# Expert retrieval with 112 pair sums, one-hot products on GpSimd and one softmax normalisation for all heads

## The diff under test

The 16 best pairs are looked for in two rectangles of the 16 x 16 table: rows 0 to 3 with all 16 columns, and rows 4 to 15 with columns 0 to 3, 112 pairs in all. A pair's row and column are worked out from its place in this list by shifts, maxima and sums. VectorE makes the one-hot comparison for both sides in one operation; GpSimd multiplies it by the keys' names and adds the 16 products in four halving steps. ScalarE writes the exponentials straight into `picks`, and they are summed and normalised once, behind the last head. The loops over the heads are written out, and the tiles between the engines have two buffers. On GpSimd the split of head i+1 stands ahead of the naming of head i.

```diff
--- before.py
+++ after.py
@@ -1479,6 +1479,10 @@
 TG = 8
 
 
+RECT = ((0, 4, TOPK, 0), (4, TOPK, 4, 4 * TOPK))
+KC = 4 * TOPK + (TOPK - 4) * 4
+
+
 def top16(nc, dve, values, spare, best, index):
 
     for c in range(NC):
@@ -1501,7 +1505,7 @@
 
     nc, d = k.nc, k.dram
     order = [(("proj", s), s) for s in range(2)] + [(("score", s), 2 + s) for s in range(2)]
-    K2 = TOPK * TOPK
+    R = NC * TOPK
     with ExitStack() as ctx:
         sb, sem = k.stage(ctx, f"top{layer}")
         slots = Slots(sem, order)
@@ -1509,20 +1513,27 @@
         whi, wlo = sb("w_hi", [P, 2, KT, P], F32R), sb("w_lo", [P, 2, KT, P], F32R)
         hi_ready, w_split = [sem(f"w{s}_hi_ready") for s in range(2)], [sem(f"w{s}_split") for s in range(2)]
         q = sb("q", [P, 2, T])
-        score, spare = sb("score", [P, 2, NC, NK]), sb("spare", [P, NC, K2])
+        score, spare = sb("score", [P, 2, NC, NK]), sb("spare", [P, NC, NK])
         best, index = sb("best", [P, 2, NC, TOPK]), sb("index", [P, 2, NC, TOPK], U32)
-        comb = sb("comb", [P, NC, K2])
+        comb = sb("comb", [P, NC, KC])
         cv, ci = sb("cv", [P, NC, TOPK]), sb("ci", [P, NC, TOPK], U32)
-        place = sb("place", [P, 2, NC, TOPK], U32)
-        placef, indexf = sb("placef", [P, 2, NC, TOPK]), sb("indexf", [P, 2, NC, TOPK])
-        hit = sb("hit", [P, NC * TOPK, TOPK])
-        out = sb("out", [P, 3, NC, TOPK])
-        total = sb("total", [P, NC])
+        shifted = sb("shifted", [P, 2, R], U32)
+        found = sb("found", [P, 3, R])
+        indexf = sb("indexf", [P, 2, 2, R])
+        centred = sb("centred", [P, 2, R])
+        place, bound = sb("place", [P, 2, R]), sb("bound", [P, 2, R])
+        hit = sb("hit", [P, 2, 2, R, TOPK])
+        total = sb("total", [P, NC * PH])
         w_loaded, k_loaded = [sem(f"w{s}_loaded") for s in range(2)], [sem(f"keys{s}_loaded") for s in range(2)]
         w_free, q_ready, score_ready, score_free = sem("w_free"), sem("q_ready"), sem("score_ready"), sem("score_free")
-        score_seen, seen, centred, powered = sem("scores_copied"), sem("scores_seen"), sem("centred"), sem("exp_ready")
+        score_seen, listed, centre_ready, powered = sem("scores_copied"), sem("listed"), sem("centred"), sem("exp_ready")
+        named = sem("experts_named")
         ps = k.ps
         block = ctx.enter_context(nc.Block())
+
+        def of_head(n, i):
+
+            return picks[:, :, n, i * TOPK:(i + 1) * TOPK]
 
         @block.sync
         def _(sp):
@@ -1558,10 +1569,8 @@
 
         @block.scalar
         def _(act):
-            act.sem_inc(slots.free[0], 1)
-            act.sem_inc(slots.free[1], 1)
-            act.sem_inc(slots.free[2], 1)
-            act.sem_inc(slots.free[3], 1)
+            for s in range(NSLOT):
+                act.sem_inc(slots.free[s], 1)
             act.sem_inc(score_seen, 2)
 
             def scores(i):
@@ -1586,19 +1595,19 @@
                     act.sem_inc(score_seen, 1)
 
             def power(i):
-                act.wait_ge(centred, i + 1)
-                nc.scalar.activation(out[:, 2], out[:, 2], ACT.Exp).then_inc(powered, 1)
-
+                act.wait_ge(centre_ready, i + 1)
+                nc.scalar.activation(of_head(2, i), centred[:, i % 2].rearrange("p (c r) -> p c r", r=TOPK), ACT.Exp
+                                     ).then_inc(powered, 1)
 
             scores(0)
-            with act.Fori(0, PH - 1) as i:
-                scores(i + 1)
+            for i in range(PH):
+                if i + 1 < PH:
+                    scores(i + 1)
                 power(i)
-            power(PH - 1)
 
         @block.gpsimd
         def _(pool):
-            with pool.Fori(0, PH) as i:
+            def split_weights_of(i):
                 for s in range(2):
                     pool.wait_ge(hi_ready[s], i + 1)
                     nc.gpsimd.tensor_tensor(wlo[:, s].rearrange("p k n -> p (k n)"),
@@ -1606,49 +1615,81 @@
                                             whi[:, s].rearrange("p k n -> p (k n)").bitcast(F32), ALU.subtract
                                             ).then_inc(w_split[s], 1)
 
+            def name(i):
+
+                pool.wait_ge(listed, i + 1)
+                for s in range(2):
+                    h4 = hit[:, i % 2, s].rearrange("p (c r) a -> p c r a", c=NC)
+                    names = bcast(indexf[:, i % 2, s].rearrange("p (c a) -> p c a", a=TOPK), 2, [P, NC, TOPK, TOPK])
+                    nc.gpsimd.tensor_tensor(h4, h4, names, ALU.mult)
+                pool.drain()
+                h3 = hit[:, i % 2].rearrange("p s r a -> p (s r) a")
+                for n in (8, 4, 2):
+                    nc.gpsimd.tensor_tensor(h3[:, :, 0:n], h3[:, :, 0:n], h3[:, :, n:2 * n], ALU.add)
+                    pool.drain()
+                for s in range(2):
+                    h4 = hit[:, i % 2, s].rearrange("p (c r) a -> p c r a", c=NC)
+                    nc.gpsimd.tensor_tensor(of_head(s, i), h4[:, :, :, 0], h4[:, :, :, 1], ALU.add)
+                pool.drain()
+                pool.sem_inc(named, 1)
+
+            split_weights_of(0)
+            for i in range(PH):
+                if i + 1 < PH:
+                    split_weights_of(i + 1)
+                name(i)
+
         @block.vector
         def _(dve):
             dve.sem_inc(score_free, 2)
-            with dve.Fori(0, PH) as i:
+            for i in range(PH):
                 for s in range(2):
                     dve.wait_ge(score_ready, 2 * i + s + 1)
-                    dve.sem_inc(seen, 1)
-                    top16(nc, dve, score[:, s], spare[:, :, 0:NK], best[:, s], index[:, s])
+                    top16(nc, dve, score[:, s], spare[:], best[:, s], index[:, s])
                     dve.sem_inc(score_free, 1)
-                c4 = comb[:].rearrange("p c (a b) -> p c a b", b=TOPK)
-                nc.vector.tensor_tensor(c4, bcast(best[:, 0], 3, [P, NC, TOPK, TOPK]),
-                                        bcast(best[:, 1], 2, [P, NC, TOPK, TOPK]), ALU.add)
-                nc.vector.tensor_copy(indexf[:], index[:])
+                for lo, hi, width, at in RECT:
+                    n = hi - lo
+                    nc.vector.tensor_tensor(comb[:, :, at:at + n * width].rearrange("p c (a b) -> p c a b", b=width),
+                                            bcast(best[:, 0, :, lo:hi], 3, [P, NC, n, width]),
+                                            bcast(best[:, 1, :, 0:width], 2, [P, NC, n, width]), ALU.add)
+                if i >= 2:
+                    dve.wait_ge(named, i - 1)
+                nc.vector.tensor_copy(indexf[:, i % 2], index[:].rearrange("p s c a -> p s (c a)"))
                 dve.drain()
-                top16(nc, dve, comb[:], spare[:], cv[:], ci[:])
-                nc.vector.tensor_scalar(place[:, 0], ci[:], 4, None, ALU.logical_shift_right)
-                nc.vector.tensor_scalar(place[:, 1], ci[:], TOPK - 1, None, ALU.bitwise_and)
-                nc.vector.tensor_tensor(out[:, 2], cv[:], cv[:, :, 0:1].to_broadcast([P, NC, TOPK]), ALU.subtract
-                                        ).then_inc(centred, 1)
+                top16(nc, dve, comb[:], spare[:, :, 0:KC], cv[:], ci[:])
+                flat = ci[:].rearrange("p c r -> p (c r)")
+                if i >= 2:
+                    dve.wait_ge(powered, i - 1)
+                nc.vector.tensor_tensor(centred[:, i % 2].rearrange("p (c r) -> p c r", r=TOPK), cv[:],
+                                        cv[:, :, 0:1].to_broadcast([P, NC, TOPK]), ALU.subtract
+                                        ).then_inc(centre_ready, 1)
+                nc.vector.tensor_scalar(shifted[:, 0], flat, 2, None, ALU.logical_shift_right)
+                nc.vector.tensor_scalar(shifted[:, 1], flat, 4, None, ALU.logical_shift_right)
+                nc.vector.tensor_copy(found[:, 0], flat)
                 dve.drain()
-                nc.vector.tensor_copy(placef[:], place[:])
+                nc.vector.tensor_copy(found[:, 1:3], shifted[:])
                 dve.drain()
-                for s in range(2):
-
-                    nc.vector.tensor_tensor(hit[:], bcast(placef[:, s].rearrange("p c r -> p (c r)"), 2,
-                                                          [P, NC * TOPK, TOPK]),
-                                            bcast(k.c("iota")[:, 0:TOPK], 1, [P, NC * TOPK, TOPK]), ALU.is_equal)
-                    dve.drain()
-                    h4 = hit[:].rearrange("p (c r) a -> p c r a", c=NC)
-                    nc.vector.tensor_tensor(h4, h4, bcast(indexf[:, s], 2, [P, NC, TOPK, TOPK]), ALU.mult)
-                    dve.drain()
-                    nc.vector.tensor_reduce(out[:, s].rearrange("p c r -> p (c r)"), hit[:], AX.X, ALU.add)
-                    dve.drain()
-                dve.wait_ge(powered, i + 1)
-                nc.vector.tensor_reduce(total[:], out[:, 2], AX.X, ALU.add)
+                nc.vector.scalar_tensor_tensor(place[:, 0], found[:, 1], -12.0, found[:, 2], ALU.add, ALU.max)
```

(20 more changed lines are left out.)

## The computation

```python
PEER_HEADS, N_KEYS, PEER_TOPK, PEER_HALF = 8, 128, 16, 128
q = (xb @ w_q).reshape(t, PEER_HEADS, 2, PEER_HALF)
s = jnp.einsum('thsk,shnk->thsn', q, keys).astype(jnp.float32)
sv, si = lax.top_k(s, PEER_TOPK)
comb = (sv[:, :, 0, :, None] + sv[:, :, 1, None, :]).reshape(t, PEER_HEADS, PEER_TOPK * PEER_TOPK)
cv, ci = lax.top_k(comb, PEER_TOPK)
i1 = jnp.take_along_axis(si[:, :, 0], ci // PEER_TOPK, axis=-1)
i2 = jnp.take_along_axis(si[:, :, 1], ci % PEER_TOPK, axis=-1)
eid = (i1 * N_KEYS + i2).reshape(t, PEER_HEADS * PEER_TOPK)
gate = jax.nn.softmax(cv, axis=-1).reshape(t, PEER_HEADS * PEER_TOPK)
```

## The kernel as it stood

| what | before |
|---|---|
| median of 3 runs (lowest to highest) | 6452.19 us (6446.47 to 6452.47) |
| profiled execution | 6448.12 us |
| span in the profile | 6446.3 us |
| VectorE busy over the span | 4659.9 us (72%) |
| TensorE busy over the span | 4846.8 us (75%) |
| ScalarE busy over the span | 1666.9 us (26%) |
| GpSimd busy over the span | 1619.9 us (25%) |
| TensorE, VectorE, ScalarE, GpSimd busy in one head of layer 0's retrieval (1523.08 to 1563.04 us, 39.96 us) | 19.45, 36.99, 6.41, 6.39 us |

### Profiler output for the unedited kernel

One profiled execution on the slowest core, in us unless ns is written; L12 is line 12 of the kernel. 1 busy time (PEld: TensorE's weight loads), 2 busy tenths in 40 slices (PEclk: granted clock), 3 DMA queues, 4 the chain that ended last, 5 costly groups with the idle time before them and its releaser, 6 DMA issues. The chain is left out here.

```text
span 6446.3 us, 86274 instructions
## 1 busy us (share of the span) xinstructions
PE 4846.8 (75%) x28546; PEld 4396.5 (68%) x28546; DVE 4659.9 (72%) x8489; ACT 1666.9 (26%) x2238; POOL 1619.9 (25%) x1060
## 2 busy tenths in 40 slices
PE   7677776754369999888577777777744379998887
PEld 1366676754369898888566666667744379998886
DVE  0255555369879999999455555555379879999998
ACT  0022222211343333332221111221211433333332
POOL 0000000011036666665000000000011046666664
PEclk9788888877689999999798888898977699999998
DMA  7211100100179999998000000000110289999996
GB/s 270 89 33 37 37 27 17 53 30 29 69 283 369 366 369 349 349 349 311 29 24 24 24 21 16 20 21 20 52 37 22 104 333 369 369 369 343 347 352 243
DMA packets 397661, 1059.23 MB, mean 164 GB/s; under 512 B 36464, under 2 KB 143216, under 8 KB 390384
## 3 DMA queue, kind: packets, MB, share of 16 engines
q0 software_dynamic: 147456, 536.94, 22.5%
q1 hardware_dynamic: 249968, 519.27, 22.2%
HBM read 998.92 MB, written 57.15 MB: 164 GB/s over the span
## 5 line engine op out<-in xcount | busy, mean ns | idle before, releaser
L1996 POOL DMA_INDIRECT dense_rows<-in_peer_u_rows,dense_expert_ids x512 | 760.8, 1486 | 891.2 <-DVEq L2012 473.4
L1604 POOL TENSOR_TENSOR top_w_lo<-top_w,top_w_hi 128x1024 fp32r<-128x1024 f32 x32 | 95.3, 2997 | 3423.2 <-ACTq L1572 3423.2
L1996 POOL DMA_INDIRECT dense_rows<-in_peer_v,dense_expert_ids x512 | 763.5, 1491 | 457.9 <-DVE sparse_acc L2052 349.8
L1906 PE MATMUL psum<-dense_a_hi,dense_v_hi 128*128 128x384 f32 x2048 | 704.6, 344 | 146.3 <-DVE residual L2039 143.7
L1891 PE MATMUL psum<-peer_in_hi,dense_u_hi 128*128 128x384 f32 x2048 | 697.8, 341 | 97.3 <-PE psum L1906 48.8
L1906 PE MATMUL psum<-dense_a_hi,dense_v_lo 128*128 128x384 f32 x2048 | 690.4, 337 | 0.0
L1906 PE MATMUL psum<-dense_a_lo,dense_v_hi 128*128 128x384 f32 x2048 | 690.1, 337 | 0.0
L1891 PE MATMUL psum<-peer_in_hi,dense_u_lo 128*128 128x384 f32 x2048 | 688.3, 336 | 0.0
L1891 PE MATMUL psum<-peer_in_lo,dense_u_hi 128*128 128x384 f32 x2048 | 688.0, 336 | 0.0
L2052 DVE SCALAR_TENSOR_TENSOR sparse_acc<-dense_rows,dense_weights,sparse_acc 128x1024 f32<-128x1024 f32 x512 | 656.2, 1282 | 37.1 <-DVE sparse_acc L2052 8.9
L2047 DVE CUSTOM_DVE_ANT_0 dense_rows<-dense_rows,sparse_in 128x1024 f32<-128x1024 f32 x512 | 605.1, 1219 | 0.0
(11 more groups left out here) (336 smaller groups left out, 10277.1 us busy)
## 6 DMA issues: line engine op xcount, KB each, us to landing
dense_u<-in_peer_u SPq DMA_DIRECT2D x256, 512.0 KB, 5.9
dense_v<-in_peer_v SPq DMA_DIRECT2D x512, 256.0 KB, 7.9
mod_w<-in_w_mod SPq DMA_DIRECT2D x24, 2048.0 KB, 7.7
gate_matrix<-gate_stage SPq DMA_DIRECT2D x12, 4096.0 KB, 11.2
dense_g<-gate_matrix SPq DMA_DIRECT2D x128, 384.0 KB, 7.9
gdn_w<-in_gdn_w_in SPq DMA_DIRECT2D x48, 512.0 KB, 3.3
ssd_w<-in_ssd_w_in SPq DMA_DIRECT2D x40, 512.0 KB, 3.3
top_w<-in_peer_w_q SPq DMA_DIRECT2D x32, 512.0 KB, 3.6
```

Of the source, the lines that this page charges most:

```text
L1604: nc.gpsimd.tensor_tensor(wlo[:, s].rearrange("p k n -> p (k n)"), w[:, s].rearrange("p k n -> p (k n)"), whi[:, s].rearrange("p k n -> p ...
L1906: last = nc.tensor.matmul(ps[:, 2 + t, 0:ND], w[:, q % 4, cut], x[:, at], start=(e == 0 and m == 0), stop=(e == XB - 1 and m == 2))
L1996: pool.indirect_dma_start(out=rows[:, f % NBUF], out_offset=None, in_=table, in_offset=bass.IndirectOffsetOnAxis(ap=eid[:, c, p:p + 1], ax ...
```

## Timing with the edit

The kernel now needs 2.5% less time.

The changed kernel takes 6291.31 us, the median of four runs (6288.02 to 6292.98), against 6450.95 us before (four runs, 6446.47 to 6452.47): a ratio of 0.9753, with a 95% interval from 0.9736 to 0.977. It is 159.6 us faster, and the forecast was 6345.

The account below looks back on a forecast made before the run. VectorE bounds retrieval at first, then the GpSimd naming loop: 5 x 27 + 3 x 37 + 16 = 262 us a layer against about 316, 54 less; two layers give 108 us, so 6345 us, range 6280 to 6415.

Parts of the forecast that it names:

- the new loop: Retrieval, per two heads: GpSimd names head i, splits head i+2, then projection and score; 37 us against VectorE's 27.
- VectorE isn't the new pace: Retrieval: VectorE's head falls from 40 to about 27 us, but it then waits on the 37 us from GpSimd's naming to score.
- Ten microseconds at every second head: Retrieval: VectorE waits about 10 us at every second head, having 27 us of other work in 37 us.
- The naming taken at 16 us: GpSimd in retrieval: naming a head should take 11 to 16 us and some overhead; 16 was taken.
- the split's 3.2 us beside VectorE against 2.35 alone: GpSimd in retrieval: times for one split of 1024, from which the naming's 11 to 16 us was sized.
- The stretch from the split's start to the copied score: Retrieval: from a weight split's start on GpSimd to the copied score, put at 21.3 us.
- three loops: Retrieval, per layer: three waits-included loops of 37 us each, beside five heads of 27 and a last naming.
- the last naming: End of each layer's retrieval: one more GpSimd naming, 16 us, added to the layer's sum.
- VectorE's head taken at 27 us: Retrieval: VectorE's work per head falls from 40 to about 27 us; five such heads count in a layer.
- The lists: VectorE in retrieval: twenty-five list operations shrink from 256 to 112 elements, 412 to 279 ns, saving 3.3 us per head.
- the smaller edits: VectorE, per head: shorter pair sums, no softmax or copies, no loop, against four new index operations; 2 us net saved.
- The way to a slower kernel: GpSimd's short strided sums cost over twice a plain element: naming 45 us, layer 378 us, time 6575 us; slower 0.05.

## Review

### Why the forecast had the right direction and fell short

**The main cause.** VectorE set the pace of the retrieval, and the change took work off it: its work for a head fell from 40.0 to 25.5 us (1370.11 to 1395.57 us in head 0), and with its new waits the heads follow each other about 30 us apart. The two retrievals gave 143 of the 155 us between the two traces. With the naming (the products and sums that turn a pair's place into key names) put back on VectorE alone, the kernel took 6371.6 us instead of 6291.3, and 61 us of that were in the retrievals. With all 256 pairs put back alone it took 6350.7 us, 40 us of it in the retrievals; the rectangles alone, in the kernel before, shortened its retrievals by 53.6 us. So the naming's move is the larger part and the rectangles the next. What was not run alone is the one normalisation, the written-out loops and the second buffers. The parts don't add up, because they share one limit: the new loop.

**What the naming's move consists of.** Some 40 of its 61 us are, by estimate, a collision and not the products and sums. With the naming back on VectorE, the split of the weights on GpSimd fell beside VectorE's two-operand work in five heads of each layer; these took 35.3 to 35.7 us, the others 31.3 to 31.5 (ten times about 4 us). In the kernel before it was so too: a head with a split beside its products took 39.8 to 40.0 us in layer 0, the one without (1614.59 to 1652.12 us) 37.5. In the changed kernel the split stands behind the naming and mostly falls beside VectorE's lists.

**VectorE isn't the new pace: right.** The forecast said that naming a head, splitting the weights of the next head but one, projecting and scoring take longer than VectorE's head, so VectorE waits. In the trace it waits 22.4 us in heads 2 to 7 for the first score. With the split put ahead of the naming, nothing else changed, these waits vanished, which shows the loop.

**Ten microseconds at every second head: wrong in size and shape.** Over two heads the waits were to sum to the loop (naming, split, projection, score) less VectorE's head, 37 - 27 = 10 us. Measured, it is 32.7 - 25.5 = 7.2, and it came as 3.0 to 4.3 us ahead of every head from head 2 on. The pair sums of head 1 met the first split behind a naming and lost 3.4 us there, which shared the wait out between odd and even heads.

**The naming taken at 16 us: the term that was mis-sized.** It measured 12.0 us. The reason for a high figure was the split's 3.2 us beside VectorE against 2.35 alone, taken for any work of VectorE; but GpSimd now works while VectorE makes its lists, and neither slows the other. The list operations take 275 to 285 ns as before, the split 2.37 us. The trace before held the sign: its split of 1380.40 us fell beside list operations and took 4.67 us for two tiles, that is 2.34 for one. The stretch from the split's start to the copied score took 20.5 us; the forecast put it at 21.3, where its own times give 21.2. The loop is 32.7 us instead of 37 (three loops, 13 us a layer), the last naming 12.5 instead of 16 (4 us).

**VectorE's head taken at 27 us.** It measured 25.5: five heads, 7.5 us a layer. The lists shrank by 3.7 us and not 3.3 (263 ns on 112 elements, where the forecast took 279, the time on 128), and the smaller edits saved about 3.3 us and not 2 (what is left of the 14.5 us by which the head fell). With the measured terms the sum is 5 x 25.5 + 3 x 32.7 + 12.5 = 238 us; from the first list to the end of the last naming the trace has 243 (1370.11 to 1613.08), and the 3.4 us of head 1 are most of the rest. The kernel before took 314 (1374.85 to 1689.02). So a layer gave 71 us and not 54, which is 34 of the 54 us by which the forecast missed.

**The phase taken as the only place where time moves: wrong by 16 us.** In the mixer of layer 1, which nobody edited, VectorE waited 3.2 us at each of seven turns of the loop over heads, and 0.7 us after the change. It was long in the kernel before, with the naming on VectorE, with all pairs and with the rectangles alone, and short in the changed kernel and with the split moved ahead. The list of waits names no engine and no transfer for the long wait, but the trace's DMA records do: in the kernels with a long wait a packet of an instruction queue (q14) begins inside each one, seven of seven, and VectorE goes on 2.0 to 2.1 us after it; the queue moves 33 or 34 packets in the seven turns. In those with a short wait it moves none (89 over the whole span, against 105 to 124). So the long wait, by these times, is a fetch of instructions at the loop's turn. What makes one program fetch at every turn and another at none stays open: 32 small instructions ahead of the loop in the changed kernel, or 93 in the kernel before, left the wait as it was (6293.1 and 6452.9 us). No run shows that the retrieval's new work causes it, so these 16 us came by chance, as far as is known.

The Trainium skill, "Runtime: NRT & Kernel Launch", section "Instruction fetch mechanics", says that a taken branch to a target outside the sequencer's window of two blocks stalls until the block is fetched. The wait at the loop's turn, with a packet of instructions inside, agrees with that; the runs here don't show which program falls on which side.

**The way to a slower kernel: it did not come.** Short strided sums on GpSimd were to cost over twice a plain element. They cost 2.24 to 2.38 ns an element, against 2.30 for the products; only the last, over 80 single elements, cost 4.0, and it is 0.6 us of a naming.

### What to carry to other kernels

When work moves to a second engine, write down that engine's order of work and follow the loop through it: here the naming stood ahead of a split that had been ready for 7 us, and that set the pace. Before mending such an order, look at what the second engine will then run beside: with the split put ahead of the naming, VectorE's wait of 22.4 us a layer went away, and 6 us of it were gained, for the two engines' two-operand work now fell together. Compare the untouched stages too: 16 of 155 us, and in one variant 11 us the other way, came from a loop that nobody had edited, and the transfers of the instruction queue are where to look.

### What the runs showed of the hardware

VectorE's list operations run at full speed beside GpSimd (275 to 285 ns with and without), but its operations with two tensors, and a cast, are held up beside it: two pair sums 4.18 us against 0.81 beside a split, a cast of 160 elements 1.59 against 0.23 beside a naming, a 2560-element comparison 3.83 against 2.83 as a mean of eight. GpSimd loses as well: the split of two tiles took 6.39 us beside VectorE's products and 4.67 beside its lists. The Trainium skill, "SBUF — State Buffer", section "Who interferes with whom", says that a VectorE instruction with at most one SBUF input, outside the two-port modes, doesn't contend with GpSimd, while two SBUF inputs do against a GpSimd instruction that reads SBUF, and that copies and casts can. The traces agree on each of the three.

The turn of one loop on VectorE cost about 3.2 us or 0.7 us, nearly the same in all seven turns of a kernel, with the loop's own code unchanged; another 2 us a turn appeared a few instructions behind the turn in one kernel (22.2 us against 8.0). Each of the long waits holds the start of an 8 KB packet of the instruction queue, 2.0 to 2.1 us ahead of VectorE's next instruction, and with the short ones that queue moved nothing.
